# Attention with bias and row extreme in one operation, the sink as an extra column, and paired heads on the array's halves

**Profiler page.** The page is one execution under the profiler, slowest core; times in us unless marked ns, Lnnn a source line. Parts: engine busy times, 40 slices in busy tenths (PEclk is TensorE's granted clock), DMA queues, the critical chain, the costliest instruction groups (busy, mean ns, idle before and its releaser), DMA issues.

```text
span 1404.9 us, 14652 instructions
## 1 busy us (share of the span) xinstructions
PE 1173.1 (84%) x5994; PEld 590.7 (42%) x5994; DVE 407.3 (29%) x911; ACT 290.4 (21%) x677; POOL 220.6 (16%) x218
## 2 busy tenths in 40 slices
PE   6999999995789699598888847999999689778881
PEld 3444445664689545232223214464445433222220
DVE  2511220334356524111111113029943411111114
ACT  3111211205343201111111102016641111111111
POOL 1000000343662000111110002003310111111002
PEclk9999999898899899699999978998999789999996
DMA  9111100000000352699999971026000569999974
GB/s 368 62 60 60 62 0 0 0 0 0 3 2 18 138 241 88 244 401 430 430 430 427 425 319 44 0 81 298 1 1 30 228 233 427 425 431 429 426 308 188
DMA packets 26684, 272.65 MB, mean 194 GB/s; under 512 B 7072, under 2 KB 7600, under 8 KB 16688
## 3 DMA queue, kind: packets, MB, share of 16 engines
q1 hardware_dynamic: 17392, 254.82, 43.6%
q0 software_dynamic: 9216, 16.80, 3.2%
HBM read 265.29 MB, written 23.07 MB: 205 GB/s over the span
## 4 chain that ended last, share of the span: by engine, by line
PE 60%; DMA 24%; DVE 8%; issue 4%; ACT 2%; POOL 2%; SPq 0%; POOLq 0%; DVEq 0%; ACTq 0%
DMA arena<-w_gu_dram 20%; PE bank L529 14%; PE bank L863 11%; PE bank L837 8%; PE bank L970 5%; PE bank L647 3%; PE bank L871 2%; PE bank L570 2%; PE bank L577 2%; DVE arena L1751 2%; DVE mx L1754 1%; PE bank L513 1%; DVE arena L1726 1%; PE bank L974 1%; DMA arena<-yk_dram 1%
## 5 line engine op out<-in xcount | busy, mean ns | idle before, releaser
L863 PE MATMUL bank<-arena 128*64 128x512 f32 x1024 | 257.3, 661 | 55.9 <-DMA arena<-w_gu_dram 54.1
L529 PE MATMUL bank<-arena 128*128 128x512 f32 x448 | 194.7, 594 | 0.7 <-ACT arena L1057 0.7
L863 PEld LDWEIGHTS bank<-arena 128*64 128x64 f32 x1024 | 78.9, 152 | 232.0 <-issue 158.6
L871 PE MATMUL bank<-arena 128*64 128x512 f32 x512 | 116.9, 598 | 19.2 <-ACT arena L1226 19.2
L529 PEld LDWEIGHTS bank<-arena 128*128 128x128 f32 x448 | 84.6, 190 | 107.9 <-issue 106.9
L837 PE MATMUL bank<-arena 128*128 128x512 f32 x256 | 115.2, 603 | 0.0
L1674 DVE TENSOR_TENSOR arena<-arena,bank 128x256 f32<-128x256 f32 x32 | 13.5, 421 | 303.1 <-ACT arena L1222 303.1
L1918 POOL DMA_INDIRECT yk_dram<-arena x32 | 32.0, 1001 | 432.4 <-DVE arena L1680 432.4
L1222 ACT ACTIVATE arena<-bank 128x256 f32<-128x256 f32 x32 | 12.3, 384 | 290.1 <-PE bank L863 290.1
L837 PEld LDWEIGHTS bank<-arena 128*128 128x128 f32 x256 | 48.0, 193 | 54.5 <-issue 54.4
L970 PE MATMUL bank<-arena 128*128 128x512 f32 x160 | 68.9, 593 | 0.8 <-ACT arena L1057 0.8
(11 more groups left out here) (240 smaller groups left out, 1421.8 us busy)
## 6 DMA issues: line engine op xcount, KB each, us to landing
arena<-w_gu_dram SPq DMA_DIRECT2D x32, 4096.0 KB, 23.3
arena<-w_dn_dram SPq DMA_DIRECT2D x32, 2048.0 KB, 28.7
arena<-w_in_dram SPq DMA_DIRECT2D x7, 2048.0 KB, 8.1
arena<-w_out_dram SPq DMA_DIRECT2D x2, 4096.0 KB, 12.9
arena<-yk_dram SPq DMA_DIRECT2D x16, 512.0 KB, 7.1
arena<-w_qkv_dram SPq DMA_DIRECT2D x3, 2048.0 KB, 23.0
h_dram<-arena SPq DMA_DIRECT2D x8, 512.0 KB, 2.6
arena<-mconst_dram SPq DMA_DIRECT2D x1, 2816.0 KB, 18.9
```

Of the source, the lines that this page charges most:

```text
L529: i = mm(pb[m % 4][:, :], wchunk[c % 3][:, k, (m % 4) * P:(m % 4 + 1) * P], HT[:, k, :], start=(k == 0), stop=(k == KT - 1))
L863: i = mm(out[cols, :], xT[:, k, cols], w[:, h, k, :], start=(k == 0), stop=(k == KT - 1))
L871: i = mm(pb[5 + c][cols, :], aT[:, f, cols], w[:, h, f, c * U:(c + 1) * U], start=(f == 0), stop=(f == 1))
```

**Timings so far.**

| | before |
|---|---|
| median of three runs | 1406.28 us |
| the profiled execution's own span | 1404.9 us |
| busy in 943 to 1037 us of that span: TensorE | 85.30 us |
| the same, VectorE | 85.85 us |
| the same, ScalarE | 61.75 us |
| the same, GpSimd | 33.26 us |
| granted TensorE clock, share of full speed, in that stretch | 0.91 |
| DMA in that stretch | 136 GB/s |
| first score product starts | 941.0 us |
| first product of the output projection starts | 1039.44 us |
| the four transposes of a unit, at full clock | 0.63 to 0.66 us |

**Computes.**

```python
def windowed_gqa(h, w_qkv, sinks, w_out):
    ...
    alibi = -slopes[:, :, None, None] * jnp.abs(rel).astype(f32)
    ...
        s = jnp.einsum('bqhgd,bkhd->bhgqk', qn, kn).astype(f32) * scale + alibi
        s = jnp.where(valid, s, -jnp.inf)
        p = jax.nn.softmax(jnp.concatenate([s, sink], axis=-1), axis=-1)[..., :-1]
        return jnp.einsum('bhgqk,bkhd->bqhgd', p.astype(vn.dtype), vn)
    ...
    return o @ w_out
```

**Change tried.**

- Queries are multiplied by -(1/8)/slope while they are copied out of PSUM, so that scores plus distance, times the slope, are the negated biased scores. One `tensor_tensor_reduce` per head writes them and their row minimum, which starts from the negated sink.
- The negated sink is put in column 257 of each head's row by a GpSimd copy, and the exponential with its row sum runs over 257 columns.
- The two heads of a unit now come from two key groups; their score products use rows 0 to 63 and 64 to 127 of the array and write to two banks. Score banks are two pairs.
- The product with the values runs after every fourth unit, for two key groups, which write to partitions 0 to 63 and 64 to 127 of one bank.
- VectorE copies the transposed probabilities of every odd unit (ScalarE did all) and all results.

```diff
+    for t in range(8):
+        for s in range(2):
+            c[64 * s:64 * s + 64, 993 + t] = -(HD ** -0.5) / slope_of(head_at(t, s))
...
-        SC = [units(78 + s).rearrange("p (h k) -> p h k", h=2) for s in range(4)]
-        PT = [units(82 + 2 * s, 2).rearrange("p (j h q) -> p j h q", j=2, h=4) for s in range(2)]
+        SC = [units(78 + 2 * s, 2)[:, 0:2 * (SEQ + 1)].rearrange("p (h k) -> p h k", h=2) for s in range(4)]
+        PT = [units(8 + 4 * s, 4).rearrange("p (k h j q) -> p k h j q", k=2, h=2, j=4) for s in range(2)]
+        S_BANK = [(0, 1), (6, 7)]
...
             def scores(n):
...
                 for hh in range(2):
-                    i = mm(pb[n % 2][:, hh * SEQ:(hh + 1) * SEQ], QT[rows, t, tok0:tok0 + P],
-                           KTT[rows, g // 2, b * SEQ:(b + 1) * SEQ], start=True, stop=True)
-                i.then_inc(a_s, 1)
+                    rows = slice(64 * hh, 64 * hh + 64)
+                    mm(pb[S_BANK[n % 2][hh]][:, 0:SEQ], QT[rows, t, tok0:tok0 + P],
+                       KTT[rows, t // 4, b * SEQ:(b + 1) * SEQ], start=True, stop=True).then_inc(a_s, 1)
...
             def pv(u):
...
                 for kt in range(2):
-                    i = mm(pb[4 + u % 2][rows, :], V[:, 2 * b + kt, g * HD:(g + 1) * HD], PT[u % 2][:, kt, :, :],
-                           start=(kt == 0), stop=(kt == 1))
+                    for hh in range(2):
+                        g = 2 * gp + hh
+                        i = mm(pb[4 + u % 2][64 * hh:64 * hh + 64, :], V[:, 2 * b + kt, g * HD:(g + 1) * HD],
+                               PT[u % 2][:, kt, hh, :, :], start=(kt == 0), stop=(kt == 1))
...
             def exps(n):
-                act.wait_ge(a_nb, n + 1)
+                act.wait_ge(a_sk, n + 2)
                 for hh in range(2):
-                    af(SC[n % 4][:, hh, :], SC[n % 4][:, hh, :], ACT.Exp, bias=nb[:, n % 8, hh:hh + 1],
-                       scale=HD ** -0.5, accum_out=den[:, n % 8, hh:hh + 1])
-                af(es[:, n % 8, :], es[:, n % 8, :], ACT.Exp).then_inc(a_e, 1)
+                    act.wait_ge(a_sc, 2 * n + hh + 1)
+                    i = af(SC[n % 4][:, hh, :], SC[n % 4][:, hh, :], ACT.Exp, bias=nmax[:, n % 8, hh:hh + 1],
+                           scale=-1.0, accum_out=den[:, n % 8, hh:hh + 1])
+                i.then_inc(a_e, 1)
...
             def bias_and_max(n):
...
                 for hh in range(2):
-                    v.scalar_tensor_tensor(sc[:, hh, :], negd[:, qb, :], slopes(head + hh) * HD ** 0.5,
-                                           pb[n % 2][:, hh * SEQ:(hh + 1) * SEQ], ALU.mult, ALU.add).then_inc(a_sc, 1)
-                dve.wait_ge(a_sc, 2 * (n + 1))
-                maxima = mark(v.tensor_reduce(mx[:, r, :], sc, AXX, ALU.max))
...
-                v.scalar_tensor_tensor(es[:, r, :], sink8[:, head:head + 2], HD ** -0.5, nb[:, r, :],
-                                       ALU.mult, ALU.add).then_inc(a_nb, 1)
+                    head = head_at(t, hh)
+                    dve.wait_ge(a_s, 2 * n + hh + 1)
+                    v.tensor_tensor_reduce(SC[n % 4][:, hh, 0:SEQ], pb[S_BANK[n % 2][hh]][:, 0:SEQ], dist[:, qb, :],
+                                           slope_of(head), nsink[:, 2 * t + hh:2 * t + hh + 1], ALU.add, ALU.min,
+                                           nmax[:, n % 8, hh:hh + 1]).then_inc(a_sc, 1)
...
+            for n in range(NU + 5):
+                if n < NU:
+                    bias_and_max(n)
+                if 1 <= n <= NU:
+                    denominators(n - 1)
+                if 4 <= n < NU + 3 and (n - 3) % 2 == 1:
+                    probsT_copy(n - 3)
+                if n >= 8 and n % 4 == 0:
+                    o_copy((n - 8) // 4)
...
+            def place_sinks(n):
+                if n >= 4:
+                    pool.wait_ge(a_pt, n - 3)
+                g_.tensor_copy(SC[n % 4][:, :, SEQ], nsink[:, 2 * (n % 8):2 * (n % 8) + 2]).then_inc(a_sk, 1)
+            pool.wait_ge(a_sk, 1)
+            for n in range(3):
+                place_sinks(n)
             for n in range(32):
                 pool.wait_ge(a_rd, n + 1)
-                g_.tensor_tensor(SC[n % 4], SC[n % 4], bc(den[:, n % 8, :], [P, 2, SEQ], 2), ALU.mult).then_inc(a_p, 1)
+                rows = SC[n % 4][:, :, 0:SEQ]
+                g_.tensor_tensor(rows, rows, bc(den[:, n % 8, :], [P, 2, SEQ], 2), ALU.mult).then_inc(a_p, 1)
+                if n + 3 < 32:
+                    place_sinks(n + 3)
```

More of the change, by code:

```diff
@@ L57, in persistent_constants, with slope_of, head_at @@
     c[:, 460:492] = np.arange(NEXP)[None, :] // EPG
-    return c
+    for t in range(8):
+        for s in range(2):
+            c[64 * s:64 * s + 64, 993 + t] = -(HD ** -0.5) / slope_of(head_at(t, s))
+    return c
+def slope_of(head):
+    return float(2.0 ** (-8.0 * (head + 1) / HQ))
+def head_at(t, s):
+    return (4 * s + t) if t < 4 else (8 + 4 * s + t - 4)
 def mixer_constants():
@@ L114, in distance_constants @@
     j = np.arange(SEQ)[None, :]
-    d = np.where(np.abs(i - j) <= WINDOW, -np.abs(i - j).astype(np.float64), NEG)
+    d = np.where(np.abs(i - j) <= WINDOW, np.abs(i - j).astype(np.float64), -NEG)
     return d.reshape(2, P, SEQ).transpose(1, 0, 2).reshape(P, 2 * SEQ).astype(np.float32).copy()
@@ L159, in trunk_program @@
         e_grp, iota_s, iota_p, neg_half = pc[:, 460:492], pc[:, 896:960], pc[:, 960:992], pc[:, 992:993]
+        q_scale = pc[:, 993:1001]
         gu = [units(a, 16).rearrange("p (h k n) -> p h k n", h=2, k=KT) for a in (18, 42)]
@@ L227, in trunk_program @@
         V = units(76, 2).rearrange("p (t n) -> p t n", t=NT)
-        SC = [units(78 + s).rearrange("p (h k) -> p h k", h=2) for s in range(4)]
-        PT = [units(82 + 2 * s, 2).rearrange("p (j h q) -> p j h q", j=2, h=4) for s in range(2)]
-        negd = units(90).rearrange("p (b k) -> p b k", b=2)
+        SC = [units(78 + 2 * s, 2)[:, 0:2 * (SEQ + 1)].rearrange("p (h k) -> p h k", h=2) for s in range(4)]
+        PT = [units(8 + 4 * s, 4).rearrange("p (k h j q) -> p k h j q", k=2, h=2, j=4) for s in range(2)]
+        dist = units(90).rearrange("p (b k) -> p b k", b=2)
         OT = units(91, 8).rearrange("p (m t) -> p m t", m=8)
+        S_BANK = [(0, 1), (6, 7)]
         HTOK = [units(54, 8).rearrange("p (t d) -> p t d", t=NT)] + \
@@ L280, in trunk_program @@
         flag = sb("flag", [P, 1], u32)
-        mx = sb("mx", [P, 8, 2])
+        nmax = sb("nmax", [P, 8, 2])
         den = sb("den", [P, 8, 2])
-        es = sb("es", [P, 8, 2])
-        nb = sb("nb", [P, 8, 2])
-        sink8 = sb("sink8", [P, HQ])
+        nsink = sb("nsink", [P, HQ])
         gls = sb("gls", [P, 8, HEADS, 2])
@@ L345, in trunk_program @@
         a_pm, a_pca, a_pcd = sem("qkv_done"), sem("qkv_even_copied"), sem("qkv_odd_copied")
-        a_s, a_sc, a_nb = (sem(n) for n in ("scores_done", "scores_biased", "score_negmax"))
-        a_e, a_rd, a_p, a_pt, a_pc, a_o, a_oc = (sem(n) for n in (
-            "exp_done", "den_recip", "probs_done", "probs_transposed", "probsT_copied", "attn_out", "attn_copied"))
+        a_s, a_sc, a_sk = (sem(n) for n in ("scores_done", "scores_biased", "sinks_placed"))
+        a_e, a_rd, a_p, a_pt, a_pca_t, a_pcd_t, a_o, a_oc = (sem(n) for n in (
+            "exp_done", "den_recip", "probs_done", "probs_transposed", "probsT_even_copied", "probsT_odd_copied",
+            "attn_out", "attn_copied"))
         st_y = sem("y_stored")
         X_DONE = [0, 8, 16, 24, 32]
[L355 to L359, removed]
         block = ctx.enter_context(nc.Block())
@@ L448, in _ @@
             moe_loads(0)
-            sp.dma_start(negd, dconst[:, :].rearrange("p (b k) -> p b k", b=2)).then_inc(ld_dist, 16)
+            sp.dma_start(dist, dconst[:, :].rearrange("p (b k) -> p b k", b=2)).then_inc(ld_dist, 16)
             sp.wait_ge(a_pm, 14)
@@ L981, in unit @@
             def unit(n):
-                b, qb, g, pr = n // 16, (n // 8) % 2, (n // 2) % 4, n % 2
-                return b, qb, g, pr
+                return n // 16, (n // 8) % 2, n % 8
             def scores(n):
-                b, qb, g, pr = unit(n)
-                rows = slice(64 * (g % 2), 64 * (g % 2) + 64)
+                b, qb, t = unit(n)
+                tok0 = b * SEQ + qb * P
                 if n >= 2:
@@ L990, in scores @@
                 for hh in range(2):
-                    t = 4 * (g // 2) + 2 * pr + hh
-                    tok0 = b * SEQ + qb * P
-                    i = mm(pb[n % 2][:, hh * SEQ:(hh + 1) * SEQ], QT[rows, t, tok0:tok0 + P],
-                           KTT[rows, g // 2, b * SEQ:(b + 1) * SEQ], start=True, stop=True)
-                i.then_inc(a_s, 1)
+                    rows = slice(64 * hh, 64 * hh + 64)
+                    mm(pb[S_BANK[n % 2][hh]][:, 0:SEQ], QT[rows, t, tok0:tok0 + P],
+                       KTT[rows, t // 4, b * SEQ:(b + 1) * SEQ], start=True, stop=True).then_inc(a_s, 1)
             def probs_t(n):
@@ L999, in probs_t @@
```

(75 more changed lines are left out.)

**After the run.** Change in run time: -2.6%.

The changed kernel takes 1368.88 us (median of four runs, 1368.23 to 1373.99) against 1405.48 us before, beside which it ran: a ratio of 0.9739, 95% interval 0.9719 to 0.976. The profiled execution has a span of 1367.6 us.

A forecast was written before the change was run, and what follows sets the result against it. VectorE bounds before at 2.79 us per unit; after, TensorE's 1.6 to 1.8 plus in-order waits give 1.8. 32 x (2.79 - 1.8) = 32 us saved, start/drain and gaps cancelling: 1374 us, 8 in 10 between 1362 and 1387.

The forecast's parts named there:

- VectorE sets the pace before: Between QKV products and output projection, VectorE hardly pauses; one unit (two heads, 128 queries) repeats every 2.79 us.
- six small operations per unit: VectorE's unit before: two bias operations, a 512-column reduction and six small ones; the reduction, the waiting one and four more go.
- Its sum: VectorE per unit after: 0.74 us fused pair, about 0.15 reciprocal, half a 0.69 us bank copy plus a quarter: about 1.4.
- A small operation of 0.97 us waits for GpSimd's multiplication: VectorE's operation on 128x2 elements runs beside GpSimd's 1.04 us multiplication and ends with it, read as waiting.
- The fused operation does not wait, and VectorE needs 1.4 to 1.7 us per unit: Reading one operand from PSUM, it should not wait for GpSimd; VectorE about 1.4 us, up to 1.7 for writing the minimum.
- The feared two passes with a wait: Strongest way to slower: fused operation takes two 0.75 us passes and waits for GpSimd; unit 3.4 us, kernel 1426; slower 0.04.
- GpSimd needs 1.3 to 1.4 us: GpSimd per unit after the change: its 1.04 us multiplication plus a tiny copy, about 1.3 to 1.4 us.
- TensorE: scores and values fall to half, 0.5 to 0.6 us each, beside 0.65 of transposes; 1.6 to 1.8: TensorE per unit: both products roughly halve by overlapping, as column halves do in expert products; with transposes 1.6 to 1.8 us.
- Engines waiting for each other make it 1.8 us: In-order waits between engines add a little to the 1.6 to 1.8 us of TensorE: 1.8 us per unit.
- the forecast of 1374: Predicted kernel time 1374 us, 8 in 10 between 1362 and 1387; faster by over 0.5% given 0.93.
- Start and drain cost 2 us and shorter gaps return them: Around the 32 units, a longer start and drain take back 2 us; shorter gaps give back about as much.
- The gain reaches the end: Next stage's weight loads end well inside the shortened stage and the output projection waits on TensorE, so the gain carries through.

**Why the prediction was right.**

The main cause: before the change two limits lay close together in the attention stage (from the first score product to the small transpose that opens the output projection), VectorE's chain at 2.79 us per unit of two heads and TensorE at 2.57, and the change removed both, so that a unit takes 1.71 us. 32 x (2.79 - 1.71) is 34.6 of the 37.5 us by which the stage became shorter; the kernel fell from 1405.48 to 1368.88 us. Neither half does it alone. This table has the stage, the time and the pace of each combination that was run; the pace is that of the steady part, from the timeline, values blocks included. Packed means that two products run on two halves of TensorE's array; fused means that one VectorE operation per head adds the bias and finds the row extreme. The reciprocal is the operation that lets GpSimd's multiplication start. Beside these runs the kernel before took 1405.48 to 1406.91 us.

| VectorE's work | TensorE | stage us | kernel us | us per unit |
|---|---|---|---|---|
| separate operations | unpacked (before) | 98.3 | 1405.48 | 2.79 |
| separate, reciprocal issued later | unpacked | 92.0 | 1400.27 | 2.57 |
| fused | unpacked | 89.7 | 1395.16 | 2.57 |
| separate operations | packed | 109.1 | 1416.89 | 3.3 |
| separate, reciprocal issued later | packed | 83.3 | 1389.33 | 2.3 |
| fused | scores unpacked, values packed | 77.8 | 1387.46 | 2.11 |
| fused | packed (after) | 60.8 | 1368.88 | 1.71 |

The fused rows also hold the sink's column and the move of some copies from ScalarE to VectorE, which were not tried apart.

- **VectorE sets the pace before.** Right for the kernel as it was, but the next limit lay only 0.22 us below: when VectorE alone is relieved, in either of two ways, the unit stops at 2.57 us, since TensorE unpacked needs that. The prediction counts six small operations per unit and four more of them removed; the trace has five besides the reduction, of which the change removes the waiting one and three more. Its sum is built from what stays and does not change.
- **A small operation of 0.97 us waits for GpSimd's multiplication.** Right, and shown: with the reciprocal that releases GpSimd issued after it and nothing else changed, the same operation took 0.16 us. The Trainium skill says, on the page "SBUF — State Buffer", section "SBUF: two separate sides", that GpSimd and a VectorE operation with two SBUF inputs exclude each other for a whole instruction when GpSimd reads SBUF. The trace agrees: 0.97 us beside GpSimd, 0.16 without.
- **The fused operation does not wait, and VectorE needs 1.4 to 1.7 us per unit.** Right. It took 0.48 us both at 943.27, before GpSimd's first multiplication in the stage, and at 966.54, beside one. VectorE was busy 45.77 us in the stage, 1.43 per unit. The feared two passes with a wait did not come: the two operations of a unit start 0.41 us apart.
- **GpSimd needs 1.3 to 1.4 us.** A little less: busy 36.97 us in the stage, 1.16 per unit, the tiny copy 0.19.
- **TensorE: scores and values fall to half, 0.5 to 0.6 us each, beside 0.65 of transposes; 1.6 to 1.8.** The sum is right at 1.68, but partly because errors cancel. Values halved (a step of 0.93 to 0.47 us), scores fell from 1.05 to 0.63 only, above the 0.6 allowed, and transposes take 0.58. The prediction took the overlap from the expert layers' products, on column halves; for row halves it had no measurement, and why they gain less was not tried. The page "TensorEngine Tiling (Array Packing)" of the Trainium skill, section "Key Properties", says that different tiles can work in parallel. For the two column halves the trace agrees: four products in 1.87 us, where two took 1.86.
- **Engines waiting for each other make it 1.8 us.** Mis-sized: TensorE was busy 33.75 of 34.07 us in the steady part, so the pace of 1.71 is hardly more than its own sum of 1.68. That is 32 x 0.09 = 2.9 us of the 5 by which the forecast of 1374 was too long.
- **Start and drain cost 2 us and shorter gaps return them.** Mis-sized too: beyond the units the stage gave back 2.9 us. In the first 21 us of the stage before, the granted clock (TensorE's, as a share of full speed) was 0.59; after, it was 0.82 in the first 9.6 us and 1.00 from there on. This is the likely source of the 2.9 us; no run tried it.
- **The gain reaches the end.** Right: 37.5 us in the stage, 36.6 between the medians. The next stage's weight loads were in time: the DMA engines moved 3 GB/s from 980 to 985 us and nothing from 985 us to 1000, and the stage ends at 1003.25.

**What to carry to other kernels.**

When an engine sets the pace, work out the pace of the next one before pricing the gain: here relieving VectorE alone was worth about 11 us and the packing alone lost about 11, yet together they gained 37. A small operation that takes several times its size may be waiting for a neighbour, and moving the line which starts the neighbour can be enough to show it. Look at the granted clock when TensorE gets less to do: with the packing alone it idled more, its clock fell from 0.91 to 0.73, and the block ahead of the next scores took nearly twice as long.

**What the runs showed of the hardware that was not expected.**

- Faster matrix products alone made the kernel slower. With packing and nothing else, TensorE's busy share of the stage fell from 90% to 70%, its granted clock from 0.91 to 0.73, and a block of values after an idle stretch took 3.68 us instead of 1.94. VectorE's idle time for scores rose from 1.8 to 11.8 us, and the stage by 10.8. At all six blocks that VectorE waited behind, the wait is the time from the block's start to the end of the scores less 2.63 to 2.65 us; at full clock that time is 2.57 us. So the loss is the lower clock's; what lowered it was not tried.
- Two score products on the row halves save 0.42 us of 1.05 and not half; two on the column halves save half (0.93 to 0.47 us per unit).
- The stage's start depends on the clock as well as on the work. With the scores unpacked and the values packed, products at the lower level went on until 24 us into the stage, and the full step came after 10 us with both packings. In the profiled executions this cost 4 us of the stage that no sum of units contains.
